# A weight stream with a ring of 15 buffers: the limit of four chunks in flight taken out, and six chunks split by rows

## The chip, the cores and the metric

The kernel runs on the 8 cores of one Trainium2 chip. The metric is the device time of the slowest core in microseconds (us). All eight cores run the same program, each on 64 tokens of its own (seven on the prompt, one on the sample group), and each reads the whole set of weights from HBM.

## The reference

Two layers of a decoder trunk. A layer has four sub-layers, each between two RMS norms; the products with weight matrices are nearly all of its data.

```python
def trunk(x, p, bpool, bsc, bcf, pos0, P):
    h = x
    for i in range(DEPTH):                                   # DEPTH = 2, D_MODEL = 1024, D_FF = 2816
        f = swiglu(rmsnorm(h, P['g_f1_pre'][i]), P['w_f1_gate'][i], P['w_f1_up'][i], P['w_f1_down'][i])
        h = h + 0.5 * rmsnorm(f, P['g_f1_post'][i])
        mo, a1, a2, a3 = mixer(rmsnorm(h, P['g_mix_pre'][i]), bpool[i], bsc[i], bcf[i], pos0, P, i)
        h = h + rmsnorm(mo, P['g_mix_post'][i])
        f = swiglu(rmsnorm(h, P['g_f2_pre'][i]), P['w_f2_gate'][i], P['w_f2_up'][i], P['w_f2_down'][i])
        h = h + 0.5 * rmsnorm(f, P['g_f2_post'][i])
        gate = jax.nn.sigmoid(rmsnorm(h, P['g_ple_pre'][i]) @ P['w_ple_gate'][i])
        h = h + rmsnorm((p[i] @ P['w_ple_proj'][i]) * gate, P['g_ple_post'][i])
    return rmsnorm(h, P['g_final']), ...
```

The mixer is one projection into three branches (pooling, a short convolution, a long convolution), three output projections with gates, and `w_o`. Everything is float32.

## The kernel before

All weights lie in HBM as one `stream` of 210 chunks, in the order in which TensorE uses them. A chunk is 128 rows of 8 KB (1 MB): four blocks of 128 x 512. In SBUF there is a ring `raw` of `RING = 15` such chunks. SyncE (SP) issues the stream's loads one chunk at a time; a load is one DMA, whose rows are spread over the core's 16 DMA engines, eight rows of 8 KB on each. Each ring place has a semaphore, `raw_in`, that a landed chunk raises by 16; `landed(c)` gives the value that says that chunk c is there in full, from all engines.

TensorE (`blocks`, L534) waits for `landed(c)`, multiplies the four blocks with 64 resident tokens, and raises `chunk_done`. In the first phases of layer 0 it also multiplies them with 32 tokens of a halo (L554). VectorE, ScalarE and GpSimd do the norms, gates and convolutions between the phases. A phase such as `f2_dn` ends with a norm over all its columns ("post"), which must be through before the next phase can start: its PSUM is squared and summed, the sum goes through TensorE, VectorE and GpSimd, and the scaled rows are turned to features on TensorE. The last such phases are `f2_dn` of layer 1, which ends with chunk 205, and `pg`, chunks 206 to 209 (L515), followed by two more norms and the store of `y`.

SP's program is a loop over c from 0 to 209. Ahead of a load it waits for two things:

- L448, from `FLIGHT = 4` on: chunk c - 4 has landed in full, so that at most four chunks are in flight;
- L450, from chunk 15 on: TensorE is done with chunk c - 15, whose place the load takes.

In the same loop SP issues three side loads: `p_raw` (128 KB) ahead of chunk 15, and ahead of chunk 8 before each mixer `hist` (752 KB, L445) and `pw` (256 KB, L446). ScalarE issues its own at the start (`ht`, `hh`, `pars`, `rows`), and the stores of states. The last chunk comes as two half loads (L453, L454).

```python
                if c >= FLIGHT:
                    sp.wait_ge(*landed(c - FLIGHT))
                if c >= RING:
                    sp.wait_ge(chunk_done, c - RING + 1)
```

Of the kernel before, what the change touches and what calls it, by code (L numbers as in the profile page):

```python
# [26 lines left out]
P = 128  # L27
# [78 lines left out]
NCHUNK = len(CHUNKS)  # L106
# [61 lines left out]
RING = 15  # L168


FLIGHT = 4

WARM = dict(squares=4, rms=4)

# [54 lines left out]
def build(nc, x, x_halo, par, rows_dram, p, pool_w, hist_dram, stream, y, states):  # L229
    with ExitStack() as ctx:  # L230
        def sb(name, cols, dt=F32, where=ctx):
            return where.enter_context(nc.sbuf_tensor(name, [P, *cols], dt))

        def sem(name):
            return ctx.enter_context(nc.semaphore(name))

        raw = sb("raw", [RING, CW])
# [64 lines left out]
        raw_in = [sem(f"raw_in{i}") for i in range(RING)]  # L302
# [54 lines left out]
        def chunk(c, cols=slice(0, CW)):  # L357
            return raw[:, c % RING, cols]

        def landed(c):  # L360
            return raw_in[c % RING], 16 * (c // RING + 1)

        def tiles(j):

# [70 lines left out]
        @block.sync  # L435
        def _(sp):
            for c in range(NCHUNK):
                if c == RING:
                    sp.dma_start(p_raw[:, :, :, :], p.rearrange("p (l k t) -> p l k t", l=DEPTH, t=MAIN)).then_inc(p_in, 16)
                for L in range(DEPTH):  # L440
                    if c == MIX0[L] - 8:
                        if L:
                            for ready in (seg_c, seg_s, seg_a, poolw_done):
                                sp.wait_ge(ready, L)
                        sp.dma_start(hist[:, :], hist_dram[L]).then_inc(hist_in, 16)  # L445
                        sp.dma_start(pw[:, :, :], pool_w.rearrange("p (l g d) -> p l g d", l=DEPTH, d=P)[:, L]).then_inc(pw_in, 16)  # L446
                if c >= FLIGHT:
                    sp.wait_ge(*landed(c - FLIGHT))  # L448
                if c >= RING:
                    sp.wait_ge(chunk_done, c - RING + 1)  # L450
                if c == NCHUNK - 1:

                    sp.dma_start(chunk(c, slice(0, CW // 2)), stream[c, :, 0:CW // 2]).then_inc(half_in, 16)  # L453
                    sp.dma_start(chunk(c, slice(CW // 2, CW)), stream[c, :, CW // 2:CW]).then_inc(raw_in[c % RING], 16)  # L454
                else:
                    sp.dma_start(chunk(c), stream[c]).then_inc(raw_in[c % RING], 16)
            sp.wait_ge(y_ready_out, 1)
            sp.dma_start(y[:, 0:BANK // 2], fg[:, 0:BANK // 2]).then_inc(stored, 16)
            sp.wait_ge(stored, 16 * (DEPTH + 2))

        @block.tensor
        def _(pe):
# [36 lines left out]
            def final_blocks(c):  # L499

                if c < NCHUNK - 1:
                    pe.wait_ge(*landed(c))
                for n, b in enumerate(CHUNKS[c]):
                    if c == NCHUNK - 1 and n % 2 == 0:
                        pe.wait_ge(*((half_in, 16) if n == 0 else landed(c)))
                    if b.tile:
                        continue
                    if b.start:
                        wait_before("acc", FINAL)
                        pe.wait_ge(*acc_used(FINAL - 1))  # L510
                    wait_operand(JOBS[b.q], b.k)
                    for part in range(2):
                        for tile in range(2):
                            o = (n + tile) * BANK + part * BANK // 2
                            mm = pe.matmul(final_acc(slice(MAIN * tile, MAIN * (tile + 1)), part), xb[:, b.k, :],  # L515
                                           chunk(c, slice(o, o + BANK // 2)), start=b.start, stop=b.stop, skip_group_check=True)
                        if b.stop and not part:
                            mm.then_inc(final_half, 1)
                mm.then_inc(chunk_done, 1)
# [864 lines left out]
```

## Time and profile before

| | |
|---|---|
| median of 3 runs | 692.0 us (691.93 to 692.14) |
| the profiled execution's own time | 692.58 us |
| its slowest core, core 7: first to last instruction | 691.0 us |
| the eight cores' spans | 685.3 to 691.0 us |
| busy share on core 7: PE, PEld, DVE, ACT, POOL | 76%, 27%, 14%, 11%, 11% |
| mean traffic of the core | 326 GB/s, 225.48 MB |
| DMA share of the chain that ended last | 95% |

The span of core 7 is 1.58 us shorter than the execution's own time. The profile's DMA share counts the time in which packets were under way, over 16 engines: 1.00 means that all 16 were busy, and one engine alone is 0.06. Values slightly off 1.00 come from the edges of a window.

### The profile page before, as it was taken

What the parts mean: (1) busy time and instruction counts of PE and PEld (TensorE: products, weight loads), DVE (VectorE), ACT (ScalarE), POOL (GpSimd) and SP (SyncE); (2) the same over time, 40 slices, a digit from 0 to 9 for tenths busy, and PEclk for the clock granted to TensorE, in tenths of its full rate; (3) what the DMA queues carried; (4) which work ended last, traced back from release to release, by engine and by line L of the source; (5) the groups of instructions that cost most, each with busy time, mean ns of one, the idle gap of its engine ahead of it and who ended that gap; (6) DMA issues with size and microseconds to landing.
All of it is one profiled execution on the core that took longest, in us unless ns stands there. A gap on an engine that the chain in (4) does not pass through costs nothing.

```text
span 691.0 us, 7594 instructions; the slowest of 8 cores (685.3 to 691.0 us)
## 1 busy us (share of the span) xinstructions
PE 522.7 (76%) x2628; PEld 186.2 (27%) x2628; DVE 94.2 (14%) x230; ACT 77.9 (11%) x169; POOL 73.5 (11%) x113
## 2 busy tenths in 40 slices
PE   0999999799988976665887665787667578676665
PEld 0223242323333322221332222232222132122123
DVE  0001010201632100000110000010531110000012
ACT  1011120112300110100011010002120010101001
POOL 1000000003750000000000000002580000000000
PEclk9999999989999999999999999899999999999998
DMA  8999999999999999999999999999999999999992
GB/s 240 336 341 332 339 311 340 327 337 337 331 336 336 339 338 337 337 335 335 338 335 336 333 329 317 318 335 341 335 335 331 334 335 338 341 337 333 338 340 111
DMA packets 32112, 225.48 MB, mean 326 GB/s; under 512 B 3577, under 2 KB 3961, under 8 KB 5323
## 3 DMA queue, kind: packets, MB, share of 16 engines
q1 hardware_dynamic: 31248, 222.54, 96.2%
q10 hardware_dynamic: 827, 2.46, 1.0%
q8 instruction: 22, 0.36, 0.2%
q14 instruction: 15, 0.12, 0.1%
HBM read 223.18 MB, written 1.80 MB: 326 GB/s over the span
## 4 chain that ended last, share of the span: by engine, by line
DMA 95%; PE 2%; issue 1%; DVE 0%; ACT 0%; SPq 0%; POOL 0%; POOLq 0%; DVEq 0%; ACTq 0%
DMA raw<-in_stream 95%; PE ps L515 1%; PE ps L534 0%; PE ps L603 0%; POOL rms L1148 0%; DVE ht L1033 0%; SPq L448 0%; PE ps L625 0%; SPq L450 0%; ACT xm L830 0%; POOLq L230 0%; ACT xm L820 0%; ACT xm L824 0%; DVE var L990 0%; ACT gt L817 0%
## 5 line engine op out<-in xcount | busy, mean ns | idle before, releaser
L534 PE MATMUL ps<-raw,xb 128*64 128x512 f32 (+1 forms) x1184 | 273.0, 587 | 75.0 <-DMA raw<-in_stream 64.1
L534 PEld LDWEIGHTS ps<-raw,xb 128*64 128x64 f32 x1184 | 82.7, 138 | 233.8 <-issue 230.3
L534 PE MATMUL ps<-raw,mid_main 128*64 128x512 f32 x352 | 89.0, 629 | 39.9 <-DMA raw<-in_stream 39.8
L1148 POOL TENSOR_TENSOR rms<-var,minus_half 128x1 f32<-128x1 f32 (+1 forms) x22 | 12.0, 548 | 559.6 <-DVE var L990 559.6
L534 PEld LDWEIGHTS ps<-raw,mid_main 128*64 128x64 f32 x352 | 25.6, 141 | 98.7 <-issue 98.6
L947 DVE TENSOR_TENSOR gs<-ps,sig 128x256 f32<-128x256 f32 (+1 forms) x24 | 9.7, 402 | 259.5 <-ACT sig L778 259.5
L1175 POOL TENSOR_TENSOR prod<-cseg,pars 128x496 f32<-128x496 f32 x32 | 36.8, 1182 | 5.7 <-DVE cc L1070 5.3
L554 PE MATMUL ps<-raw,xh 128*32 128x512 f32 (+1 forms) x288 | 37.2, 594 | 0.0
L744 ACT ACTIVATE z<-ps,rms 128x512 f32<-128x512 f32 (+1 forms) x30 | 19.8, 658 | 133.7 <-PE ps L534 99.3
L534 PE MATMUL ps<-raw,ys 128*64 128x512 f32 x96 | 22.4, 598 | 7.3 <-DMA raw<-in_stream 6.3
L778 ACT ACTIVATE sig<-ps 128x256 f32<-128x256 f32 (+1 forms) x28 | 10.3, 368 | 126.1 <-PE ps L564 125.9
L1070 DVE TENSOR_REDUCE cc<-prod 128x16 f32<-128x496 f32 x32 | 21.0, 666 | 24.5 <-POOL prod L1175 24.5
L1020 DVE TENSOR_TENSOR fg<-ps,gain 128x512 f32<-128x512 f32 x6 | 4.2, 692 | 140.0 <-ACT xm L830 140.0
L625 PE MATMUL ps<-ident,ht 128*128 128x128 f32 x32 | 6.7, 304 | 16.3 <-DMA ht<-in_x 10.4
L830 ACT ACTIVATE xm<-ps 128x512 f32<-128x512 f32 x6 | 3.6, 597 | 135.4 <-PE ps L534 109.8
L564 PE MATMUL ps<-ident,z 128*128 128x128 f32 x112 | 18.8, 288 | 0.0
L564 PEld LDWEIGHTS ps<-ident,z 128*128 128x128 f32 x112 | 11.7, 140 | 22.8 <-issue 22.8
L617 PE MATMUL ps<-ident 128*128 128x128 f32 x112 | 16.0, 286 | 1.8 <-DVE part L1013 1.8
L534 PE MATMUL ps<-raw,xm 128*64 128x512 f32 x64 | 14.8, 598 | 3.3 <-DMA raw<-in_stream 2.1
L617 PEld LDWEIGHTS ps<-ident 128*128 128x128 f32 x112 | 13.6, 191 | 7.6 <-issue 7.6
L554 PEld LDWEIGHTS ps<-raw,xh 128*32 128x32 f32 x288 | 6.0, 110 | 28.7 <-issue 28.3
L863 ACT ACTIVATE gain<-ps 128x512 f32<-128x512 f32 x9 | 5.4, 597 | 68.3 <-PE ps L642 68.3
(124 smaller groups left out, 239.8 us busy)
## 6 DMA issues: line engine op xcount, KB each, us to landing
raw<-in_stream SPq DMA_DIRECT2D x209, 1024.0 KB, 12.5
hist<-in_hist SPq DMA_DIRECT2D x2, 752.0 KB, 14.6
raw<-in_stream SPq DMA_DIRECT2D x2, 512.0 KB, 9.3
out_states<-kept ACTq DMA_DIRECT2D x1, 752.0 KB, 3.3
out_states<-hist ACTq DMA_DIRECT2D x1, 752.0 KB, 4.6
pw<-in_pool_w SPq DMA_DIRECT2D x2, 256.0 KB, 15.3
pars<-in_par ACTq DMA_DIRECT2D x1, 348.5 KB, 15.0
ht<-in_x ACTq DMA_DIRECT2D x1, 256.0 KB, 9.2
```

The source lines that it names most:

```text
L515: mm = pe.matmul(final_acc(slice(MAIN * tile, MAIN * (tile + 1)), part), xb[:, b.k, :], chunk(c, slice(o, o + BANK // 2)), start=b.start, ...
L534: mm = pe.matmul(acc(b.q, slice(MAIN * tile, MAIN * (tile + 1)), to), stationary(j, b.k), chunk(c, cols), start=b.start, stop=b.stop, skip ...
L554: mm = pe.matmul(hacc(b.q, slice(at, at + HALO), to), s, chunk(c, cols), start=b.first_pair, stop=b.last_pair, skip_group_check=True)
L564: mm = pe.transpose(fm(q)[:, k, :], z[:, n % 2, k * P:(k + 1) * P], ident[:, :])
L617: pe.matmul(acc(q, slice(0, P), slice(0, P)), ident[:, :], ident[:, :], start=True, stop=True, skip_group_check=True)
L625: mm = pe.transpose(ps[:, TURNB, k * P:(k + 1) * P], src[:, k * P:(k + 1) * P], ident[:, :])
L744: act.activation(z[:, n % 2, cols], acc(q, slice(0, P), cols), ACT.Copy, scale=scale).then_inc(z_ready, 1)
L778: act.activation(parts(sig, q), right(q) if j.ph == "glu" else left(q), f).then_inc(sig_ready, 1)
L947: after(step(dve.tensor_tensor(g, left(q), parts(sig, q), ALU.mult)))
L1070: dve.tensor_reduce(cc[:, u // PARTS, first:first + MAIN // PARTS], prod[:, n % 2, :].rearrange("p (w k) -> p w k", k=CK), AXIS.X, ALU.add ...
L1148: pool.tensor_tensor(rms[0:rows, r:r + 1], var[0:rows, r:r + 1], minus_half[0:rows, :], ALU.pow).then_inc(rms_ready, 1)
L1175: pool.tensor_tensor(prod[:, n % 2, :].rearrange("p (s r k) -> p s r k", r=SLEN, k=CK), src, w, ALU.mult).then_inc(prod_ready, 1)
```

## The change

`FLIGHT` and its wait go: a chunk's load waits for nothing but its ring place. Six chunks (17, 52, 87, 122, 157 and 192) are loaded by two DMAs each, rows 0 to 119 and rows 120 to 127, both on the semaphore of the chunk's place, which then rises by 32; `landed` counts that in. 120 rows are eight rows for each of 15 engines, and the last eight rows go out as a DMA of their own.

```diff
-FLIGHT = 4
+
+SPARED = tuple(range(17, NCHUNK, 35))
+FEW = 8
...
         def landed(c):
-            return raw_in[c % RING], 16 * (c // RING + 1)
+            return raw_in[c % RING], 16 * (c // RING + 1 + sum(1 for b in SPARED if b <= c and b % RING == c % RING))
...
-                if c >= FLIGHT:
-                    sp.wait_ge(*landed(c - FLIGHT))
                 if c >= RING:
                     sp.wait_ge(chunk_done, c - RING + 1)
...
+                elif c in SPARED:
+                    at = c % RING
+                    for r in (slice(0, P - FEW), slice(P - FEW, P)):
+                        sp.dma_start(raw[r, at, :], stream[c, r]).then_inc(raw_in[at], 16)
                 else:
                     sp.dma_start(chunk(c), stream[c]).then_inc(raw_in[c % RING], 16)
```

SP's program before, from the load of chunk 13 to that of chunk 17 (a row's names are the DMA's target and source, its size in rows x elements, and the semaphores that SP waits on first):

```order
L456 DMA raw<-in_stream 128x2048 [waits raw_in9]
L456 DMA raw<-in_stream 128x2048 [waits raw_in10]
L439 DMA p_raw<-in_p 128x256
L456 DMA raw<-in_stream 128x2048 [waits raw_in11,chunk_done]
L456 DMA raw<-in_stream 128x2048 [waits raw_in12,chunk_done]
L456 DMA raw<-in_stream 128x2048 [waits raw_in13,chunk_done]
```

The same place now, from the load of chunk 0 to the side loads ahead of the first mixer (line numbers are those of the changed kernel):

```order
L460 DMA raw<-in_stream 128x2048 x15
L441 DMA p_raw<-in_p 128x256
L460 DMA raw<-in_stream 128x2048 [waits chunk_done] x2
L458 DMA raw<-in_stream 120x2048 [waits chunk_done]
L458 DMA raw<-in_stream 8x2048
L460 DMA raw<-in_stream 128x2048 [waits chunk_done] x7
L447 DMA hist<-in_hist 128x1504
L448 DMA pw<-in_pool_w 128x512
```

The order of the loads is the same; the waits on `raw_in` are gone, 15 loads go out at once, and six of the loads have become pairs. No other engine's instructions move.

## Rows read from the trace of the kernel before

**Rows 1.** The page: tenths busy and GB/s in 40 slices.

```profile
DMA  8999999999999999999999999999999999999992
GB/s 240 336 341 332 339 311 340 327 337 337 331 336 336 339 338 337 337 335 335 338 335 336 333 329 317 318 335 341 335 335 331 334 335 338 341 337 333 338 340 111
```

**Rows 2.** Core 7's chain that ended last: start us, us, what.

```profile
654.19 13.00 DMA raw<-in_stream
667.19 0.24 issue
667.43 1.95 PE ps L534 x8
...
673.99 1.95 PE ps L515 x16
675.94 0.31 PE ps L596 x2
676.25 4.92 PE ps L515 x44
```

**Rows 3.** SP's waits on core 7: us in total, times, longest us.

```profile
SPq L448 <- DMA raw<-in_stream: 568.8, 206, 8.2
```

**Rows 4.** Stages of core 7: engines' busy us (x), TensorE clock, DMA share, GB/s.

```profile
20.00:60.00 40.00, 40.00 (x226) 11.20 (x222) 2.93 (x10) 4.34 (x9) 1.06 (x2) 1.00 1.00 335
300.00:360.00 60.00, 42.42 (x200) 16.22 (x202) 6.46 (x17) 4.43 (x11) 2.63 (x7) 1.00 1.00 339
560.00:620.00 60.00, 43.36 (x200) 15.52 (x200) 5.08 (x13) 6.19 (x13) 1.10 (x2) 1.00 1.00 337
620.00:667.00 47.00, 29.97 (x142) 10.49 (x142) 2.27 (x6) 1.82 (x4) 0.00 (x0) 1.00 1.00 334
```

**Rows 5.** The last landings of core 7, in short stretches, same columns.

```profile
672.00:673.00 1.00, 0.49 (x3) 0.33 (x4) 0.76 (x2) 0.15 (x1) 0.00 (x0) 1.00 1.00 410
673.00:674.00 1.00, 0.32 (x4) 0.11 (x4) 0.58 (x2) 0.58 (x2) 0.00 (x0) 1.00 0.46 180
674.00:675.00 1.00, 1.00 (x10) 0.82 (x12) 0.18 (x1) 0.00 (x0) 0.00 (x0) 1.00 0.06 25
675.00:676.00 1.00, 1.00 (x11) 0.53 (x8) 0.00 (x0) 0.00 (x0) 0.00 (x0) 1.00 0.07 29
676.00:677.00 1.00, 1.00 (x10) 0.77 (x12) 0.16 (x1) 0.00 (x0) 0.34 (x1) 1.00 0.06 25
677.00:678.00 1.00, 1.00 (x14) 0.64 (x12) 0.00 (x0) 0.00 (x0) 0.21 (x1) 1.00 0.03 8
```

**Rows 6.** The same for core 2.

```profile
672.00:673.00 1.00, 1.00 (x12) 0.56 (x8) 0.00 (x0) 0.00 (x0) 0.00 (x0) 1.00 0.31 119
673.00:674.00 1.00, 1.00 (x11) 0.71 (x12) 0.16 (x1) 0.00 (x0) 0.53 (x1) 1.00 0.13 53
674.00:675.00 1.00, 1.00 (x14) 0.64 (x12) 0.00 (x0) 0.00 (x0) 0.01 (x1) 1.00 0.13 49
```

**Rows 7.** Spans and granted clock of two cores.

```profile
core 2: 687.7 us, clock 0.979
core 7: 691.0 us, clock 0.981
```

**Rows 8.** Core 7 around the second `hist` load: the chain that ended last.

```profile
424.74 16.59 DMA raw<-in_stream
```

**Rows 9.** The page's DMA issues: KB each, median us from issue to landing.

```profile
raw<-in_stream SPq DMA_DIRECT2D x209, 1024.0 KB, 12.5
hist<-in_hist SPq DMA_DIRECT2D x2, 752.0 KB, 14.6
...
rows<-in_rows ACTq DMA_DIRECT2D x1, 36.0 KB
```

**Rows 10.** Stretches of core 7 after that load, columns as in rows 4.

```profile
432.00:434.00 2.00, 0.62 (x2) 0.33 (x4) 0.00 (x0) 0.00 (x0) 0.00 (x0) 0.54 1.00 356
434.00:436.00 2.00, 2.00 (x7) 0.54 (x4) 0.00 (x0) 0.00 (x0) 0.00 (x0) 0.50 0.72 213
```

## The prediction, made before the change was run

> **What bounds the kernel now.** I read the page's slices first, then the chain, then SP's waits, then stretches of my own. In the slices the DMA engines are at nine tenths or more from the second slice to the last but one, and the traffic keeps to about 335 GB/s [rows 1]. The chain agrees: it is loads of the stream, one after the other, until 667.19 us; that is the landing of chunk 205, the end of `f2_dn` [rows 2]. From there it is TensorE and the small engines.
>
> So the first question is whether the limit of four chunks keeps the DMA engines from working. SP waits at L448 for 568.8 us in 206 waits [rows 3], which looks like much, but the reader should set it against the stages: the DMA share is 1.00 in each of them and the traffic 334 to 339 GB/s [rows 4]. All 16 engines have work nearly all the time; SP waits because the queues are full enough. The same rate stands at 20 to 60 us, early, and at 620 to 667 us, late. It is no rate of the engines themselves: between 672 and 673 us, when other cores are through, core 7 gets 410 GB/s [rows 5], and one engine alone moves 25 GB/s, while at 335 GB/s each of 16 has 21. What the cores share sets the 335, and a deeper queue doesn't change it.
>
> What is left is the end. On core 7 the share falls to 0.46 in the stretch from 673 us and then to 0.06, 0.07, 0.06 [rows 5]. 0.06 is one engine of 16: fifteen are through at about 673.4 us, and one works alone until about 677.2 us, **3.8 us behind the rest**. On core 2 the share is 0.13 for two us [rows 6]: there two engines are late, from about 672.2 to 675.0 us, 2.8 us. A chunk counts when its slowest engine is through, so chunk 205 too lands late by that much. The kernel's end hangs on the slowest engine of the slowest core.
>
> **The change part by part**, against the profiled execution's 692.58 us (span 691.0 us [rows 7], 1.58 us around it; 0.58 us above the median of 692.0, which I take off at the end).
>
> *The wait at L448 goes.* In the stages nothing is gained: the share is 1.00 [rows 4]. SP then waits at L450 for TensorE. That wait ended none of SP's waits so far, as all long ones are of L448 [rows 3]; TensorE is thus never 11 chunks behind, and four or more chunks always stay in flight, which 1.00 shows to be enough. SP's side loads go out earlier, but stand behind up to 15 chunks instead of four; they come in the same place of the order, so they land when they do now. The 15 loads at the start share the engines with ScalarE's four loads as four do now: nothing.
>
> One place gains: after the second `hist` load the limit did starve engines. A piece of 16.59 us stands in the chain there against the usual 12.5 [rows 8, 9], and from 434 to 436 us the share is 0.72 [rows 10]: 0.28 x 2 = 0.56 us, **-0.6 us**.
>
> *The six split chunks.* A chunk takes an engine 12.5 / 4 = 3.13 us [rows 9], 0.39 us for a row of 8 KB. The one engine without rows in six chunks is relieved of 6 x 3.13 = **18.8 us**. The eight rows of each go to other engines; if eight take one each, these get 6 x 0.39 = **+2.35 us**. The page's one load whose rows don't divide by 16, `rows` with 36 KB, is listed without a landing time, unlike all others [rows 9]: a sign that it doesn't use all 16 engines. By the Trainium skill (DMA: Bandwidth & Descriptors, Why a DMA increments its semaphore by 16 and not by 1) a DMA from SP takes the largest number up to 16 that divides its rows, and the lowest-numbered engines: 15 for 120 rows, 0 to 7 for the 8. By that the sum stays as it is; without it the relief could be nothing (a rival below).
>
> The trace has no load of 120 rows. Its cost beyond the moved rows lies between nothing and what an odd load costs here: `hist`, 0.73 of a chunk, lands after 14.6 us where a chunk takes 12.5 [rows 9], 2.1 us more, times six 12.6 us. I take nothing: with many chunks queued on each engine they needn't be in step. Six more DMA issues lie in SP's waiting time.
>
> *What the freed engines do.* This is the term that decides. The limit also held the fast engines back: none could be more than four chunks ahead of the slowest. Since the total is shared, each us that a fast engine was kept back went to slow ones. Without the limit nothing does that but the ring. How far would a slow engine fall behind by itself? From below: the 3.8 us of now. From above: at 434 us the engines ahead had run out of work, so they led by up to three chunks, 9.4 us [rows 10]; that in 434 us is 2.2%, and over 667 us 14.4 us. The relief of 18.8 us is more than both, so the relieved engine, if it is the slow one, is late no longer.
>
> But core 2 has two late engines [rows 6], and only one is relieved. The other gets up to 2.35 us more and may drift. Its lag, 2.8 us now, comes to between 2.8 us (the limit did nothing for it) and 14.4 us. I take 7 us, nearer the lower end, because a pair at 2.8 us pulls less than core 7's one at 3.8. Then it is 7 - 2.8 + 2.35 = 6.55 us later; as an engine that is left alone runs at 25 instead of 21 GB/s, 6.55 x 0.84 = 5.5 us. Core 2's span becomes 687.7 + 5.5 = 693.2 us [rows 7], with 1.58 us 694.8, less 0.58: **694.2 us**. Core 7, without its one late engine, ends below that: 691.0 - 0.6 and up to 5.7 less (next part). Core 2 would then be the slowest core. I forecast 694.0 us.
>
> **The rivals.**
>
> *All engines end together (faster).* If no other engine drifts, core 7's 3.8 us spread over 16 engines: chunk 209 lands at 673.4 + 0.24 + 0.1, some 673.7 us, and chunk 205 four chunks of 3.13 us earlier, at 661.2 instead of 667.19. TensorE starts on chunk 206 now 6.8 us after that landing and needs 7.18 us for the four [rows 2]: 675.2 us. The last chunk alone needs 16/44 of 4.92 us after its landing [rows 2]: 675.5 us. Today these end at 681.17, so -5.7 us at best: 686.3. With the 2.35 us on eight engines it is **688.7 us**. For it: core 7 shows one late engine only. Against it: core 2.
>
> *The gain and the drift cancel.* The relieved core wins what the next engine loses, **692 us**.
>
> *The relief misses (slower).* If the engine without rows isn't the late one, or the 120 rows run on all 16, the late one drifts freely to 14.4 us: 10.6 x 0.84 = 8.9 us, **700.9 us**. It decides where the page's DMA share shows one engine alone for over 8 us at the end. No row tells which engine is late.
>
> *Two late engines on every core (slower).* Then core 7 too has an unrelieved one at 7 us: 691.0 - 0.6 + (7 - 3.8 + 2.35) x 0.84 = 695.1 us, with 1.0 around it **696.1 us**. Rows 5 speak against it, with one engine alone. The Trainium skill (DMA: Bandwidth & Descriptors, Latency and other measured facts) has engines 7 and 15 as usually slower in traces, with a guess at a cause that doesn't touch loads from SP; by it, the change relieves 15 and gives 7 a row more in each of the six.
>
> **How the numbers follow.** Within 0.2% (1.4 us) is about what a measurement of this kernel can't tell from no change. The forecast (an unrelieved engine on a core with two) 0.36; all together 0.32; cancelled 0.18; relief misses 0.08; two on every core 0.06. The forecast and the last two are slower, 0.50. The range must reach from the better half of the faster case, 687.5 us, over the forecast with a lag of up to 12 us (698.4) to near the missed relief: 687.5 to 700.0 us. The slower cases' own range is 693.4 to 700.
>
> **What would show it.** In SP's waits L448 is gone, and waits on `chunk_done` at the ring stand in its place. The stages keep 1.00 and about 335 GB/s; more than 340 would mean that the limit cost throughput, and my zero is wrong. At the end the share of 0.06 or 0.13 lasts over 5 us on the slowest core in the forecast, under 2 us in the faster case, over 8 us where the relief misses. The slowest core is one of those that were not slowest, with chunk 205 landing later than 667 us. If chunk 205 lands before 665 us on every core, the forecast is wrong.

## The result

The change is slower: 714.5 us (median of 4, 714.2 to 717.37) against 691.96 us for the kernel before, ratio **1.033** (95% 1.0306 to 1.0353). The forecast was 694.0 us, in a range from 687.5 to 700.0. The profiled execution took 714.2 us; its slowest core is core 7 with 712.7 us, the others have 702.5 to 708.9.

The page of the changed kernel, in its 40 slices of 17.8 us, answers to [rows 1]:

```profile
DMA  8999999999999999999999999999999999999962
GB/s 261 338 337 281 326 331 337 338 337 313 292 331 336 343 338 335 240 339 345 340 340 339 275 322 315 345 339 340 338 254 344 334 347 340 343 267 343 338 249 108
```

Read the two rows together. The DMA engines are as busy as before, nine tenths nearly everywhere. The traffic isn't: it keeps to about 338 GB/s, but drops at six places (281, 313 and 292, 240, 275, 254, 267). There are six split chunks. Stretches of core 7 show the places and the end, with the columns of [rows 4]:

```profile
20.00:56.00 36.00, 36.00 (x210) 10.57 (x208) 2.93 (x10) 4.34 (x9) 1.06 (x2) 1.00 1.00 335
60.00:64.00 4.00, 4.00 (x28) 0.80 (x24) 0.00 (x0) 0.64 (x2) 0.00 (x0) 1.00 1.01 205
64.00:68.00 4.00, 4.00 (x32) 2.00 (x28) 1.33 (x4) 0.66 (x2) 0.00 (x0) 1.00 1.04 209
68.00:72.00 4.00, 4.00 (x26) 0.83 (x20) 0.00 (x0) 0.00 (x0) 0.00 (x0) 1.00 0.97 383
174.00:184.00 10.00, 8.93 (x52) 3.64 (x50) 7.49 (x19) 3.24 (x7) 7.33 (x7) 1.00 1.02 216
286.00:298.00 12.00, 6.05 (x24) 2.01 (x24) 0.85 (x2) 0.39 (x1) 0.00 (x0) 0.81 1.02 229
402.00:414.00 12.00, 6.23 (x20) 1.86 (x22) 0.85 (x2) 0.94 (x2) 0.00 (x0) 0.81 1.03 223
516.00:526.00 10.00, 5.91 (x20) 1.40 (x16) 4.69 (x7) 2.25 (x4) 8.90 (x13) 0.83 1.01 235
526.00:600.00 74.00, 52.53 (x243) 20.44 (x245) 9.14 (x23) 4.56 (x10) 5.67 (x14) 0.98 1.00 335
630.00:638.00 8.00, 3.12 (x14) 0.74 (x10) 0.00 (x0) 0.69 (x1) 0.00 (x0) 1.00 1.03 227
...
680.00:684.00 4.00, 1.94 (x8) 0.57 (x8) 0.00 (x0) 0.00 (x0) 0.00 (x0) 1.00 0.93 321
684.00:686.00 2.00, 1.82 (x8) 0.57 (x8) 0.00 (x0) 0.00 (x0) 0.00 (x0) 1.00 0.92 387
686.00:688.00 2.00, 1.58 (x10) 0.57 (x8) 0.00 (x0) 0.00 (x0) 0.00 (x0) 1.00 0.86 358
688.00:690.00 2.00, 1.37 (x9) 0.41 (x7) 0.00 (x0) 0.00 (x0) 0.00 (x0) 1.00 0.42 172
690.00:692.00 2.00, 2.00 (x15) 1.19 (x11) 0.00 (x0) 0.69 (x2) 0.00 (x0) 1.00 0.26 107
692.00:694.00 2.00, 1.33 (x12) 1.14 (x10) 1.20 (x4) 0.00 (x0) 0.55 (x1) 1.00 0.12 49
694.00:696.00 2.00, 1.13 (x8) 0.71 (x10) 1.19 (x4) 0.72 (x2) 0.00 (x0) 1.00 0.13 47
696.00:698.00 2.00, 2.00 (x20) 1.38 (x18) 0.00 (x0) 0.00 (x0) 0.00 (x0) 1.00 0.06 27
```

Between the dips the stages keep 1.00 and 335 GB/s, as before. In a dip the share is 1.00 too, but the traffic is 205 to 235 GB/s: all 16 engines have a packet (one row of 8 KB) under way, and each packet takes longer. At 335 GB/s a row of 8 KB takes 16 x 8192 B / 335 GB/s = 0.39 us; at 205 it takes 0.64 us. These are means. The trace also records every packet by itself: from 20 to 56 us half of core 7's rows take 0.31 us or less, and a tail of long ones raises the mean; from 60 to 64 us the middle row takes 0.61 us, and 19 of 20 take 0.47 us or more. So nearly every row is slow in a dip. A dip of 8 us at 207 GB/s loses 8 x (335 - 207) / 335 = 3.1 us; the six lose 3.1, 3.5, 3.8, 4.0, 3.0 and 2.6 us, 20 us together. A little comes back right behind a dip: from 68 to 72 us core 7 moves 383 GB/s.

The end tells the second part. Before, the share fell from 1.00 to 0.06 between 673 and 674 us [rows 5]; now it falls from 0.92 at 684 us to 0.06 behind 696. The chain of core 7 that ended last, in order of time, answers to [rows 2]:

```profile
655.12 33.75 DMA raw<-in_stream
688.87 0.24 issue
```

Chunk 205 lands at 688.87 instead of 667.19 us, 21.7 us later, and the span is 21.7 us longer (712.7 against 691.0): everything is lost ahead of that landing. A load now takes 33.75 us from its issue, where it took 13.00, because more chunks are queued; the same total is served in the same order, so that alone costs nothing.

Last, what took the place of the wait at L448 [rows 3]: SP's waits for TensorE at the ring, and the loads' own instructions (shortest, median and longest in ns).

```profile
SPq L450 <- PE ps L558: 32.3, 11, 3.9
SPq L450 <- PE ps L538: 2.6, 1, 2.6
```

```profile
L460 SPq DMA_DIRECT2D raw<-in_stream x203: 327/2578/11115, 1.1 to 661.6; - x102
...
DMA to landing us min/median/max: 7.2/34.0/41.2
```

The ring holds SP for only 35 us in 12 waits. Mostly SP stands in the DMA instruction itself, 2.6 us in the median; the first 15 loads, which wait for nothing in the program, take it 22.65 us, and so they don't go out at once. With a landing after 34.0 us and 3.13 us for a chunk there are some 11 chunks in flight, not 15: what limits them now is the issue, not the ring.

### The profile page after: what moved, and what is told of

It is laid out like the page before. It is cut to its first block, busy times and chain, and to the rows that moved or that the text cites. A ratio compares the mean times of both kernels' runs of the same rounds, so it can differ in the third digit from the quotient of the medians.

```text
span 712.7 us, 7394 instructions; the slowest of 8 cores (702.5 to 712.7 us)
## 1 busy us (share of the span) xinstructions
PE 536.2 (75%) x2628; PEld 189.8 (27%) x2628; DVE 94.0 (13%) x230; ACT 78.0 (11%) x169; POOL 73.3 (10%) x113
## 4 chain that ended last, share of the span: by engine, by line
SPq 55%; PE 24%; DMA 17%; issue 2%; DVE 1%; ACT 1%; POOL 0%; ACTq 0%; POOLq 0%; DVEq 0%
SPq L460 52%; DMA raw<-in_stream 15%; PE ps L538 14%; PE ps L558 6%; SPq L458 3%; DMA pars<-in_par 2%; PE ps L519 1%; PE ps L580 1%; PE ps L568 1%; PE ps L646 1%; SPq L450 0%; PE ps L621 0%; DVE ht L1037 0%; PE ps L607 0%; POOL rms L1152 0%
## 5 line engine op out<-in xcount | busy, mean ns | idle before, releaser
L538 PE MATMUL ps<-raw,xb 128*64 128x512 f32 (+1 forms) x1184 | 287.7, 616 | 85.3 <-DMA raw<-in_stream 79.7
L538 PEld LDWEIGHTS ps<-raw,xb 128*64 128x64 f32 x1184 | 86.4, 144 | 253.4 <-issue 249.7
L538 PE MATMUL ps<-raw,mid_main 128*64 128x512 f32 x352 | 86.8, 613 | 38.2 <-DMA raw<-in_stream 37.9
L568 PE MATMUL ps<-ident,z 128*128 128x128 f32 x112 | 18.8, 288 | 0.0
L621 PE MATMUL ps<-ident 128*128 128x128 f32 x112 | 16.7, 294 | 1.8 <-DVE part L1017 1.8
L538 PEld LDWEIGHTS ps<-raw,ys 128*64 128x64 f32 x96 | 7.9, 136 | 20.7 <-issue 20.7
```

What stands on the lines that cost most here:

```text
L538: mm = pe.matmul(acc(b.q, slice(MAIN * tile, MAIN * (tile + 1)), to), stationary(j, b.k), chunk(c, cols), start=b.start, stop=b.stop, skip ...
L568: mm = pe.transpose(fm(q)[:, k, :], z[:, n % 2, k * P:(k + 1) * P], ident[:, :])
L621: pe.matmul(acc(q, slice(0, P), slice(0, P)), ident[:, :], ident[:, :], start=True, stop=True, skip_group_check=True)
```

## The experiments

They ran on two chips, e5 to e8 on one and the rest on the other. On both the kernel before, which ran again beside them, took 681.5 to 681.8 us, not the 692.0 us of the result; so ratios are what compares. The times in us of the first expectations were worked out for 692 us. The theories keep their letters. **T**: it is the split by rows; a load that isn't of all 128 rows puts several engines on the same way into SBUF. **U**: it is the missing limit. **V**: every further DMA has a price. **W**: it is a load on fewer than 16 engines, or the spared engine. **X**: the order in which HBM is read. V, W and X have in common that none of them looks at which rows a piece holds.

**The limit taken out alone (e1).**

```diff
-FLIGHT = 4
...
-                if c >= FLIGHT:
-                    sp.wait_ge(*landed(c - FLIGHT))
```

> The limit of four goes, no chunk is split. Theory T (the split loads run at half rate, their engines meeting in pairs on the way into SBUF): the six dips to some 205 GB/s are gone, the stages keep 335 GB/s, and what is left is one engine that is late at the end: 692 to 699 us. Rival U (the loss of the changed kernel comes from engines that drift apart without the limit): 708 to 715 us, as with the whole change, or more, since the late engine isn't relieved.

1.0039 (1.0026 to 1.0052), 684.32 us: some 2.7 us of 692. Stretches of its slowest core, core 0:

```profile
60.00:68.00 8.00, 8.00 (x50) 2.73 (x48) 0.22 (x1) 2.14 (x4) 0.00 (x0) 1.00 1.00 352
560.00:620.00 60.00, 43.07 (x192) 14.32 (x194) 3.87 (x10) 5.46 (x10) 0.55 (x1) 1.00 1.00 339
...
660.00:662.00 2.00, 2.00 (x15) 1.30 (x12) 0.28 (x1) 0.69 (x2) 0.00 (x0) 1.00 0.72 279
662.00:664.00 2.00, 1.15 (x10) 0.98 (x10) 1.20 (x4) 0.00 (x0) 0.55 (x1) 1.00 0.31 129
664.00:666.00 2.00, 1.32 (x8) 0.79 (x10) 0.90 (x3) 0.72 (x2) 0.00 (x0) 0.88 0.16 61
666.00:668.00 2.00, 2.00 (x12) 1.39 (x11) 0.00 (x0) 0.00 (x0) 0.00 (x0) 0.50 0.06 23
```

No dip at 60 us, 339 GB/s in the stages, and a tail: the engines come to their ends over some 8 us. U falls as the cause of the 3.3%; the drift that the prediction feared is there, at an eighth of the loss.

**The split alone, with the limit kept (e2).** The diff of the change without its removal of `FLIGHT`:

```diff
+                elif c in SPARED:
+                    at = c % RING
+                    for r in (slice(0, P - FEW), slice(P - FEW, P)):
+                        sp.dma_start(raw[r, at, :], stream[c, r]).then_inc(raw_in[at], 16)
```

> The limit of four stays, the six chunks come as 120 and 8 rows. Theory T: six dips with a DMA share of 1.00, each some 3 to 3.7 us dear: 710 to 715 us. Rival U: the limit keeps the engines together, 691 to 693 us.

1.0274 (1.0247 to 1.0302), 699.8 us. A stretch of core 4 after the first split chunk:

```profile
60.00:66.00 6.00, 6.00 (x35) 1.45 (x34) 0.00 (x0) 1.75 (x3) 0.00 (x0) 1.00 1.04 195
```

The dip is there without the change of the limit. 0.0274 and e1's 0.0039 make 0.031, about what the whole change costs (e12: 0.0326).

**Two equal halves instead, all 16 engines in both (e3).**

```diff
+PIECES = 2
...
+                    for r in (slice(P // PIECES * i, P // PIECES * (i + 1)) for i in range(PIECES)):
```

> The limit of four stays; the six chunks come as 64 and 64 rows, so that all 16 engines have eight rows again, no engine is spared, but each engine's rows are other ones than in a load of 128. Theory T (rows that fall to engines in another way than in a load of 128 make engines share the way into SBUF; two engines on each, rows take twice 0.31 us): dips as with 120 and 8 rows, 706 to 714 us. Rival W (what costs is a load on fewer than 16 engines, or the spared engine): 691 to 693 us. Rival V (a second DMA for a chunk costs by itself): 706 to 714 us too, so the next run is needed to tell T from V.

1.0253 (1.0231 to 1.0275). So it isn't the odd number of 120 rows, and not the engine left out; W falls. Core 0, the same place:

```profile
60.00:66.00 6.00, 6.00 (x42) 2.36 (x40) 0.41 (x1) 0.99 (x3) 0.00 (x0) 1.00 0.99 221
```

In these 6 us the eight cores move 191 to 235 GB/s where the stages move 335, with all engines busy. The Trainium skill (SBUF — State Buffer, Door 1: The DMA port swizzle) has a DMA's bandwidth hang on how many of 16 ports of SBUF its partitions reach; 64 neighbouring rows reach half of them, and for that half it gives some 218 GB/s. The trace's 191 to 235 lie around that figure. It isn't a close test: the 6 us carry more than the one chunk, and the two halves together reach all ports.

**Eight pieces of 16 rows (e4).** As e3, with

```diff
+PIECES = 8
```

> The limit of four stays; the six chunks come as eight loads of 16 rows, one row for each engine and load. Theory T: 16 neighbouring rows lie on a quarter of the ways into SBUF, so four engines share one, and a row takes about 1.24 us instead of 0.62: packets of some 1240 ns in the dips, six times 6 to 7 us dearer than before, 726 to 735 us. Rival V: seven more DMAs for a chunk instead of one, seven times the loss of the changed kernel's split, over 800 us. Rival W: 691 to 693 us.

1.0213 (1.0184 to 1.0242): **T's size missed**. Four engines on one way should have made it 726 to 735 us against 692, and it costs no more than two halves. Core 2 shows the dip at a somewhat lower rate, but not at a quarter of the stages' 335:

```profile
60.00:62.00 2.00, 2.00 (x10) 0.48 (x8) 0.00 (x0) 1.69 (x3) 0.00 (x0) 1.00 1.04 176
62.00:64.00 2.00, 2.00 (x16) 0.59 (x16) 0.00 (x0) 0.06 (x1) 0.00 (x0) 1.00 1.03 209
64.00:66.00 2.00, 2.00 (x15) 0.35 (x12) 0.00 (x0) 0.00 (x0) 0.00 (x0) 1.00 1.00 180
```

By the trace's single packets the middle row takes 0.76, 0.63 and 0.68 us in these three stretches, not the 1.24 us of theory T. V fell here: with 42 more DMAs, not the 800 us that a price for each would have given. That engines out of step, each in another of the eight pieces, meet less often would explain the size; it is argued, not shown.

**Two loads of all 128 rows and half the columns (e5).**

```diff
+                    for w in (slice(0, CW // 2), slice(CW // 2, CW)):
+                        sp.dma_start(raw[:, at, w], stream[c, :, w]).then_inc(raw_in[at], 16)
```

> The limit of four stays; the six chunks come as two loads again, but each with all 128 rows and half the columns, so every engine keeps the rows that it has in a whole load. Theory T (it is the rows that an engine gets: in a split by rows, engines come in each other's way on the SBUF side): no dips, a ratio of 0.998 to 1.002. Rival V (a second DMA for a chunk costs by itself): 1.02 to 1.03, as with 120 and 8 rows.

1.0013 (1.0004 to 1.0023), and core 6 shows no dip:

```profile
58.00:68.00 10.00, 10.00 (x62) 3.25 (x62) 0.56 (x2) 2.41 (x5) 0.00 (x0) 1.00 0.98 347
```

The same number of DMAs and of bytes as in e3, cut the other way, costs a twentieth of it. It is the rows.

**One load of 128 rows, read from every other row of two chunks in HBM (e6).**

```diff
+                    sp.dma_start(raw[:, at, :], stream.rearrange("c p w -> (c p) w")[c * P:(c + 2) * P:2]).then_inc(raw_in[at], 16)
```

> The limit of four stays; the six chunks come as one load of 128 rows each, but are read from every other row of two chunks in HBM: the SBUF side is that of a whole load, the HBM side has another order. These six chunks then hold other weights than they should. Theory T: no dips, 0.998 to 1.002. Rival X (what an engine reads one after the other in HBM sets its rate): dips to 200 to 250 GB/s, 1.01 or more.

1.0006 (0.9995 to 1.0017). This other order in HBM costs nothing: X falls. What is left is the side of SBUF: which rows a load fills there.

**Sixteen loads of eight rows, the rows four apart (e7) or neighbours (e8).** As many DMAs of the same size; only the rows of a piece differ.

```diff
+                    for i in range(PIECES):                                        # PIECES = 16
+                        r = slice(32 * (i // 4) + i % 4, 32 * (i // 4) + i % 4 + 29, 4)     # e7
+                        r = slice(8 * i, 8 * i + 8)                                         # e8
+                        sp.dma_start(raw[r, at, :], stream[c, r]).then_inc(raw_in[at], 16)
```

> The limit of four stays; the six chunks come as 16 loads of eight rows, on eight engines, with rows four apart (0, 4, ... 28, and so on): under theory T, with ways into SBUF that change every four rows, eight engines then use eight different ways, and each engine stays on its own. Eight engines carry 16 rows of such a chunk instead of eight: 8 x 0.39 = 3.1 us more in each, up to 19 us over six, less what the limit's four chunks hide: a ratio of 1.00 to 1.03, and rows of 0.31 us in the dips. Rival V: 15 more DMAs for a chunk, over 1.1.

> As the run before it, with the same number of loads, rows and engines, but eight neighbouring rows in each load. Theory T: eight engines meet on two ways; rows of 0.62 to 1.24 us in the dips, 16 x 0.3 to 0.9 us = 5 to 15 us more for each of six chunks than with rows four apart: 1.04 to 1.13 more than that run's ratio. Rivals V, W and X give both runs the same time within 0.005.

e7: 1.0205 (1.0183 to 1.0226); e8: 1.0368 (1.0329 to 1.0408). Core 3 of e7 in the dip:

```profile
60.00:62.00 2.00, 2.00 (x10) 0.48 (x8) 0.00 (x0) 1.64 (x3) 0.00 (x0) 1.00 0.52 213
62.00:64.00 2.00, 2.00 (x16) 0.54 (x16) 0.00 (x0) 0.11 (x1) 0.00 (x0) 1.00 0.55 217
64.00:66.00 2.00, 2.00 (x15) 0.35 (x12) 0.00 (x0) 0.00 (x0) 0.00 (x0) 1.00 0.51 152
```

Core 6 of e8:

```profile
60.00:62.00 2.00, 2.00 (x14) 0.30 (x10) 0.00 (x0) 1.23 (x3) 0.00 (x0) 1.00 1.01 242
62.00:64.00 2.00, 2.00 (x12) 0.49 (x8) 0.00 (x0) 0.00 (x0) 0.00 (x0) 1.00 0.99 225
64.00:66.00 2.00, 2.00 (x19) 1.13 (x18) 0.00 (x0) 0.17 (x1) 0.00 (x0) 1.00 1.01 197
```

This pair is worth a close look, because the rates are alike and the causes are not. In e7, from 60 to 64 us, the share is 0.52 and 0.55: about half the engines stand idle, and the other half move 213 GB/s, so a row takes 8 x 8192 B / 213 GB/s = 0.31 us, less than the usual 0.39. That is the time of the middle row in the stages too: these engines aren't slow, they are too few. In the last 2 us, at 152 GB/s, a row takes 0.43 us, so e7 isn't free of slow rows to its end. In e8 the share is 1.00, and 16 engines move 197 to 242 GB/s, 0.54 to 0.67 us for a row. The same bytes in the same number of loads take about twice as long a row when the rows are neighbours. V, W and X wanted equal times within 0.005; the difference is 0.0163. T has the sign and the slow rows, but **its size of 0.04 to 0.13 missed** again. Why all 16 engines show packets in e8 and only half in e7 no row tells.

**Other limits: three (e9) and six (e10) chunks.**

```diff
-FLIGHT = 4
+FLIGHT = 3        # e9; e10: 6
```

> The kernel before, with a limit of three chunks instead of four, nothing split. If the limit's worth is that it keeps the late engine's lag small, three chunks shorten the lag at the end by up to 3 us: a ratio of 0.996 to 1.000. [...]

> The kernel before, with a limit of six chunks, nothing split. If the lag grows with the room that the limit leaves, between the kernel before and the one without a limit (1.0039): 1.000 to 1.004.

e9: **0.9962** (0.9949 to 0.9974), 679.08 us, faster than both kernels; e10: 1.0024 (1.0013 to 1.0035). With 3, 4, 6 and no limit the ratios are 0.9962, 1, 1.0024 and 1.0039; the intervals of the last two overlap. Core 2 of e9, its slowest:

```profile
560.00:620.00 60.00, 42.25 (x200) 14.95 (x198) 4.23 (x10) 6.31 (x12) 0.00 (x0) 1.00 1.00 344
...
664.00:665.00 1.00, 1.00 (x12) 0.66 (x10) 0.00 (x0) 0.00 (x0) 0.00 (x0) 1.00 0.34 127
665.00:666.00 1.00, 1.00 (x12) 0.69 (x10) 0.00 (x0) 0.00 (x0) 0.00 (x0) 1.00 0.06 25
666.00:667.00 1.00, 1.00 (x14) 0.64 (x12) 0.00 (x0) 0.00 (x0) 0.00 (x0) 1.00 0.00 0
```

Three chunks in flight still keep the share at 1.00, and one engine is alone for about 1 us, not the 3.8 us of [rows 5]. A tighter limit makes the engines finish together. The trace's records of `raw_in` show that directly, since each engine raises it when it is through with its rows of a chunk. At chunk 205 the last of the 16 comes behind the middle one by 1.1 to 2.0 us on the eight cores of e9, 4.6 to 5.4 in the kernel before (on the chip of the result), 3.1 to 6.7 in e10 and 1.8 to 8.1 in e1.

**No limit and two halves (e11), and the whole change once more (e12).** e11 is e1 and e3 together; e12 is the diff of the change.

> No limit, and the six chunks as 64 and 64 rows: the dips of a split by rows, and no engine spared. With the limit this split cost 1.0253. If the two parts of the change add up, 1.027 to 1.031; if sparing the last engine was worth something, the whole change (next run) is below it by 0.003 or more beyond what the two splits differ by with the limit (1.0274 and 1.0253), that is, at 1.028 or less.

> The whole change, on the same chip as the experiments: 1.031 if the limit's removal (1.0039) and the split (1.0274) add up and sparing an engine brings nothing, 1.026 or less if it takes away the lag that the removal brings.

1.0325 (1.0299 to 1.0351) and 1.0326 (1.0304 to 1.0348), where sums of the parts gave 1.031 at most; the intervals take that in. The change spares the last engine six chunks, e11 spares none, and they take the same time: the relief brings nothing that these runs can tell, though the intervals would hide a gain of some 2 us. e12 shows one thing more. Its cores end between 696.8 and 701.0 us, but core 0 at 682.1. Stretches of core 0:

```profile
60.00:68.00 8.00, 8.00 (x52) 2.80 (x52) 1.33 (x4) 1.12 (x3) 0.00 (x0) 1.00 0.99 256
174.00:184.00 10.00, 8.93 (x50) 3.55 (x48) 7.33 (x19) 3.23 (x7) 7.34 (x8) 1.00 0.99 289
286.00:298.00 12.00, 9.18 (x40) 4.26 (x40) 0.00 (x0) 0.69 (x1) 0.00 (x0) 0.57 1.00 340
```

The first three dips are shallower from one to the next, 256, 289 and 340 GB/s, and the third is none, with the same loads as on the other cores. In e2, core 2 ends at 680.5 us and the others between 685.5 and 698.3. So the same loads don't always make the rows slow; that it hangs on how the engines happen to stand to each other is argued, not shown.

## Why the prediction was wrong

**The step that failed** is the cost of the split, a term of the sum that was put at nothing. Of the load of 120 rows the prediction said that its cost "lies between nothing and what an odd load costs here", 2.1 us, "times six 12.6 us. I take nothing: with many chunks queued on each engine they needn't be in step." The split alone costs 0.0274 x 692 = 19 us (e2), 3.2 us for each of the six chunks. That is more than the upper bound, and the reason given for zero didn't hold: in the dips no engine lacks work, but each row takes 0.64 instead of 0.39 us. Nor did the range carry the prediction's own bound: 694.0 + 12.6 would have put its end at 706.6 us, not at 700.0.

The bound came from the wrong row. `hist` was taken as the nearest odd load since it has 752 KB, yet it goes to 128 rows; e5 shows that narrower loads of all rows cost 0.0013 together. No load of the kernel before fills 120 or 64 rows at chunk size, so its trace held no row for this.

**The limit, in the stages: right.** Without L448 the share stays 1.00 and the rate as it was (335 GB/s in the change, 339 in e1). The sign that was named for it, waits at the ring, came only in part: 35 us of L450; the rest is SP standing in the DMA instruction. The 0.6 us after `hist` can't be told apart in any run.

**The drift: right in kind, not in size.** The prediction held that the limit kept fast engines back, and that without it a slow one falls further behind. The four limits of e9, before, e10 and e1 stand in order, in time and in the largest lag of the last engine (2.0, 5.4, 6.7 and 8.1 us), which is what the mechanism asks for. e1 has +2.7 us (1.8 to 3.6). That this is near the forecast's net of +2.0 is luck: the 2.0 is for a change that relieves one engine, and for a late engine that drifts freely, as in e1, the prediction had 8.9 us.

**The relief: a second step that failed.** 18.8 us less work for one engine was to make it no longer late. e11 has no relief and ends as e12. The records of `raw_in` say why: the relieved engine was not the late one. On core 7 of the changed kernel one engine raises `raw_in` of chunk 18, the first behind a split chunk, 5.7 us ahead of the middle one of the 16. Behind the next four splits (chunks 53, 88, 123 and 158) it leads by 11.3, 16.4, 19.4 and 20.0 us, while the last engine stays behind by 3.3, 4.0, 6.6 and 8.6 us, and by 11.6 at chunk 205. At chunk 89 some engine leads by 10.6 to 16.7 us on all eight cores, in e1 and e11, which spare none, by 3.1 at most. So the relief made an engine that wasn't late run ahead. That is the condition of the rival of the missed relief, which had a chance of 0.08. As its sign it asked for one engine alone for over 8 us at the end. Core 7, the slowest, has two engines and then one for the 6 us from 692 us (0.12, 0.13, 0.06), which was the sign of the forecast. Core 4 of the changed kernel comes to that mark:

```profile
684.00:688.00 4.00, 3.14 (x24) 2.56 (x22) 1.63 (x4) 1.08 (x3) 0.55 (x1) 1.00 0.06 27
688.00:692.00 4.00, 3.32 (x29) 2.33 (x30) 0.92 (x3) 0.33 (x2) 0.55 (x1) 1.00 0.07 27
```

That rival's 700.9 us are not what happened all the same, since 19 of the 22.5 us are the split's. The sign that 120 rows don't use all 16 held: the page lists these loads without a landing time, like `rows` in [rows 9], while e3's halves have one (12.2 us). The pages' counts of packets under 512 B agree. e3's six further loads on all engines add 96 to the 3577 of the kernel before, 16 for each load; the change adds 42, seven for each pair, so a pair has 23 where a whole load has 16: 15 engines for the 120 rows and 8 for the 8. e7 and e8 add 672 each, which is eight engines for each of their 16 loads.

```profile
raw<-in_stream SPq DMA_DIRECT2D x6, 960.0 KB
...
raw<-in_stream SPq DMA_DIRECT2D x6, 64.0 KB
```

**The slowest core: wrong.** Core 2 was to be last, for its two late engines; it is the first to end, at 702.5 us, and core 7 is last again. In the other three runs of the changed kernel the last is core 5, 6 and 7: the prediction took one execution's order of the cores for a fixed one.

**The sum, put right:** 692 + 19 (split) + 2.7 (drift) = 713.7 us, against 714.5, with the ratios of e2 and e1 taken over from their chip.

**Cause, and what stays open.** Shown: the loss sits with the split by rows (e1, e2); it is no matter of the number of DMAs (e5), of the order in HBM that e6 tried, nor of the odd count (e3); and rows that are neighbours take about twice as long as rows four apart (e7, e8). That engines meet on the way into SBUF is the reading that fits these; it is argued, as no row names a way. By the Trainium skill (DMA: Bandwidth & Descriptors, The descriptor swizzle) a load of 128 rows gives each engine partitions that are written through one port. No run here shows ports; if other loads deal the rows otherwise, two engines can meet on one. Two rows after each other at e7's 0.31 us would take 0.62 us, and the change shows 0.64. Not settled: the sizes in e4 and e8, why single cores, as core 0 of e12, escape the dips, and why some engine is late at all.

## What to carry to other kernels

Keep the big loads at all 128 rows, and when one has to be cut, cut its columns: six of 210 chunks cut by rows cost 2 to 3.7% (e2 to e4, e7, e8), cut by columns 0.1%. Read the DMA share and the GB/s side by side: a share of 1.00 at 205 GB/s is a transfer in trouble that the share alone hides. A limit on loads in flight can pay even where it starves no one, because it makes the engines end together; here three chunks were better than four, by 0.4%. Before relieving an engine, make sure that it is the late one: here the relieved one was not, and the work taken from it bought nothing.

## What the runs showed of the hardware

- The 16 engines can be busy all the time at 205 to 235 GB/s (change) or at 335: how long a row takes hangs on which rows the loads in flight fill.
- Eight engines alone moved 213 to 217 GB/s (e7), 0.31 us for a row of 8 KB; sixteen at 335 take 0.39 in the mean, half of their rows 0.31 or less.
- Engines of one core need not keep step: with the rows of five chunks less to do (5 x 3.13 = 15.7 us), one came to lead the middle of the 16 by 20.0 us (change, core 7).
- SP's own issue holds it back: with no limit in the program a load's DMA instruction took 2.6 us in the median and up to 11.1, with about 11 chunks of 1 MB in flight.
- With three chunks of 1 MB in flight the share is still 1.00, at 339 to 344 GB/s (e9).
